# Index scores in row groups and cached value products in column groups, in a two-layer decoder step

## The chip, the core and the metric

The kernel runs on one core of a Trainium2 chip. The metric is the device time of one launch in microseconds. The core has a matrix engine (PE, with its weight loads listed as PEld), a vector engine (DVE), an activation engine (ACT), a general engine (POOL) and a queue engine (SP) that issues most weight loads from memory. Each engine works through its own list of instructions in order and waits for the others by semaphores.

## What is computed

Two layers of a decoder for a prompt of 512 tokens and 8 samples of one token each (520 columns together, D = 1024, all f32). Layer 0 is a short convolution beside an mLSTM, layer 1 is sparse attention; each layer ends in a squared-relu MLP. The change lies in layer 1:

```python
# layer 1, both groups of tokens
isc = einsum('bthe,ble->bthl', qi, kidx) * 32**-0.5          # 4 index heads of 32
isc = einsum('bthl,bth->btl', relu(isc), wi) * 0.5           # mask k_pos <= q_pos
i_val, i_idx = top_k(isc, topk)                              # keys that DSA attends to
# three attention branches over the cache of a sample: selected (s), DSA (d), window (w)
p = masked_softmax(q @ k * 64**-0.5 - slope * dist, mask)
o = einsum('btgrl,blgd->btgrd', p, v)                        # 8 heads, 2 kv groups, 64 wide
```

A sample has 256 cached rows (two pages of 128) and one new row. The samples' attention runs over all 8 heads of a sample at once; the rows of the wrong kv group are dropped when the result is placed.

## The kernel before

Everything lies transposed, features on partitions and tokens along the row. Projections are products in f32r, split into a high part of weights and inputs and two low parts, 48 products of 260 columns to a tile of 128 output features (`split_tile`). Layer 1's input projection has 18 tiles, in the order of `O_NAMES`: misc (with the index keys), kd, vd, qi (index queries), then qd0 to qd3, kc, vc, ks, vs, kw, vw, qn0 to qn3. For each tile ACT drains the bank and rounds the high part of a coming weight; POOL then computes that weight's low part (line 788), four tiles ahead.

**Index scores of the prompt.** After tiles 4, 5 and 6 PE computes the scores of query blocks 3, 2 and 1 (512, 384 and 256 keys). The four index heads of 32 features lie on partitions 0 to 127 of one tile (`big[:, L["qi"]]`). `kiz` holds the keys four times, 512 columns each, zero except in the 32 rows of one head: POOL fills it with zeros (line 911), DVE copies the keys into the four bands of rows (`index_keys`, line 2486). One product of 128 rows per head then gives that head's scores in a bank of its own (banks 4 to 7). ACT takes the relu of each, DVE weighs and adds them (`indexer_scores`, lines 2395 and 2396, then 2399, 2400) and runs the top-k search in steps of 8 keys (`top_keys`, lines 2409 to 2413), 48 steps in all, spread over the tiles that follow. At tile 8 DVE also places the samples' DSA queries (line 2450). The next part begins when DVE has done all steps and drained two banks (line 2522).

**The loop over attention units.** 96 units (query block, pair of heads, branch) run in a pipeline written out by hand, one iteration `t` each: scores on PE for two units at odd `t` (`pair_scores`), reduction on DVE (line 2684), exponent on ACT (line 1904), transposes on PE three iterations later, products with the values (`pair_values`). The samples' attention is woven in: from t = 12 each step `k` has two iterations, `sample_step` and `sample_rest`. Branches s, d and w begin at k = 10, 19 and 28. In each, keys are transposed and multiplied (`cached_keys`, in the first 257 columns of bank 7), scores are softmaxed, weights transposed into `PTs` (two halves of 128 keys, 8 columns for each sample's heads), and then `cached_values` multiplies: in four quarters, two samples each, the cache of values (128 keys by 128) is stationary and the 8 columns of `PTs` move, into columns 192 to 255 of bank 7. The quarters stand at k = base + 8 and base + 9. The last one raises `pvs_mm`; DVE adds the result at `sample_result` (lines 2625, 2627, 2629) and places it two branches at a time (line 2638). The next branch's keys wait for that addition (`pb_ev`), since they share bank 7. `pvs_mm` also lets the ring slot of the cache go, for a coming weight load on SP.

Of the kernel before, what the change touches and what calls it, by code (L numbers as in the profile page):

```python
# [77 lines left out]
def build(nc, x_prompt, x_sample, state_conv, state_C, state_n, state_m, cache_kv, cache_idx, cache_win, page_table,  # L78
# [20 lines left out]
    with ExitStack() as ctx:  # L99
# [39 lines left out]
        def piece(n):  # L139
# [7 lines left out]
            free_b sq_done sum_r mu_ok cen_p y_split x_ready xl_p hid_lo hid_sq u_ok sp_ok outs  # L147
            c_new store_c nnew_ev ucol_ev p_raw p_ok cn_ev z_pool kiz_ok mm_a mm_b cw_ok tm_a
            tm_b tms_ev cmp_mm pvs_mm x_hi xl_v hid_hi stats_mm tin_a tin_b tin xe_v xe_p fg_mm rows_ok h12_mm
# [381 lines left out]
        assert o + 1152 <= KF * T  # L531
        kiz = att[:, 3072:3072 + 2048].rearrange("p (e k) -> p e k", e=4)
        rl = [att[:, 5120 + 512 * i:5632 + 512 * i] for i in range(2)]
# [7 lines left out]
        DdS = room[0:64, o + 3 * LS:o + 4 * LS]  # L541
        o += 4 * LS
        PTs = room[:, o:o + 128].rearrange("p (t c) -> p t c", t=2)
        QI = room[:, o + 128:o + 128 + 256]
# [187 lines left out]
        def _(pool):  # L732
# [175 lines left out]


            pool.wait_ge(sm["xl_v"], len(XL_DVE) * 4)  # L910
            pool.memset(kiz[:, :, :], 0.0).then_inc(sm["z_pool"], 1)

# [68 lines left out]
        def _(pe):  # L981
# [330 lines left out]
            for idx, name in enumerate(O_NAMES):  # L1312
                if idx == 0:
                    head(1, G_IN1)
                if idx >= 4:
                    split_tile(G_IN1 + idx, xh1, xl1, between=selected if idx == 4 else None)
                if idx == 4:
                    pe.wait_ge(sm["sel_ev"], 1)
                if 4 <= idx <= 6:

                    n = idx - 4
                    i = 3 - n
                    g = G_IN1 + Z["qi"]
                    pe.wait_ge(sm["free_a"], g + 1)
                    pe.wait_ge(sm["free_b"], g + 1)
                    pe.wait_ge(sm["kiz_ok"], 4)
                    for e in range(4):
                        if n:
                            pe.wait_ge(sm["isc_r"], 4 * (n - 1) + e + 1)
                        mm(ps[4 + e][:, 0:P * (i + 1)], big[:, L["qi"], P * i:P * i + P],  # L1330
                           kiz[:, e, 0:P * (i + 1)]).then_inc(sm["isc_mm"], 1)
                if idx == 3:

                    pe.wait_ge(sm["free_a"], G_IN1 + 1)
                    pe.wait_ge(sm["free_b"], G_IN1 + 2)
                    for i in range(QT):
                        tr(ps[4][:, 60 * i:60 * i + 60], big[0:60, L["misc"], P * i:P * i + P], 60)
                    tr(ps[5][0:B, 0:60], big[0:60, L["misc"], S:T], 60).then_inc(sm["t1_mm"], 1)
# [37 lines left out]
            def sample_step(k):  # L1376
# [35 lines left out]
                for x, (br, (base, n0, where, q, n)) in enumerate(STEP.items()):  # L1412
# [13 lines left out]
                    if k == base + 8:  # L1426
                        pe.wait_ge(sm["pt_ev"], x + 1)
                        cached_values(cb, 0)
                    if k == base + 9:
                        cached_values(cb, 2)  # L1430

# [7 lines left out]

            def cached_values(cb, quarter):  # L1440

                for b in range(quarter * B // 4, (quarter + 1) * B // 4):
                    for t in range(2):
                        last = mm(ps[7][:, 192 + 8 * b:200 + 8 * b], cb[:, 2 * b + t, P:2 * P],
                                  PTs[:, t, 8 * b:8 * b + 8], start=(b == 0 and t == 0), stop=True)
                return last

            def sample_rest(k):
# [5 lines left out]
                if k == 5:  # L1454
                    compress_cached(10, NT).then_inc(sm["cmp_mm"], 1)
                for base, n0, where, q, n in STEP.values():
                    if k == base + 8:
                        cached_values(cache[where], 1)
                    if k == base + 9:
                        cached_values(cache[where], 3).then_inc(sm["pvs_mm"], 1)  # L1460

# [493 lines left out]
        def _(dve):  # L1955
# [524 lines left out]
            def index_keys():  # L2480

                dve.wait_ge(sm["z_pool"], 1)
                dve.wait_ge(sm["free_a"], G_IN1 + 1)
                dve.wait_ge(sm["free_b"], G_IN1 + 1)
                for e in range(4):
                    dve.tensor_copy(kiz[32 * e:32 * e + 32, e, :], big[0:32, L["misc"], 0:S]).then_inc(sm["kiz_ok"], 1)

# [128 lines left out]
            def sample_result(t):  # L2616

                for x, (br, (base, n0, *_)) in enumerate(STEP.items()):
                    at = START + EVERY * (base + 10) + (3 if br == "w" else 1)
                    acc = ps[7][:, 192:256]  # L2620
                    if t == at:
                        dve.wait_ge(sm["pvs_mm"], x + 1)
                        dve.wait_ge(sm["pt_ev"], x + 1)
                        if br == "s":
                            dve.tensor_copy(oN, acc).then_inc(sm["pb_ev"], 1)
                        if br == "d":
                            dve.tensor_tensor(oD, oD, acc, ALU.add).then_inc(sm["pb_ev"], 1)
                        if br == "w":
                            link(dve.tensor_tensor(oN, oN, acc, ALU.add))
                            link(dve.tensor_reduce(rsN, pbt.rearrange("p (j c) -> p c j", j=6), AX.X, ALU.add))  # L2630
# [98 lines left out]
```

## Time and profile before

| | |
|---|---|
| median of 3 runs | 1440.12 us (1439.23 to 1441.85) |
| profiled execution | 1433.04 us |
| its span, first to last instruction | 1431.2 us |
| PE busy | 1377.2 us, 96% of the span |
| DVE, ACT, POOL busy | 748.7, 505.0, 399.3 us |

The layer that changes runs from about 690 to 1000 us of the span: the input projection up to 812, the loop over units from 816 to 993. A row of a timeline gives start, duration, engine, line and operation, what is written and read, the shape, and how many records were merged; behind it, in brackets, how long the engine had been idle before and who ended that. A product in f32 has two records. The duration of a row of products includes the time in which the last one leaves the array, some 0.15 us that lie under the next one: the step to the next row's start is what it costs.

### The profile page before, as it was taken

The numbers are of one execution on the slowest core, as the hardware profiler recorded it, in microseconds if no ns is written. First come the engines' busy times: TensorE is split into PE (matmuls) and PEld (weight loads), VectorE is DVE, ScalarE is ACT, GpSimd is POOL, SyncE is SP. The second block draws the span as 40 slices with busy tenths as digits, with TensorE's granted clock in tenths as the row PEclk, the third lists the DMA queues.
The fourth block names the chain that finished last, engine by engine and source line by source line (L and its number), as shares of the span: only waits on it lengthen the run. The fifth ranks groups of instructions, "written<-read, shape, count | busy, mean of one in ns | idle before, by whom it ended". The sixth has DMA issues, their size and how long they took to land. (4 is left out here: it accounts for less than half of the span.)

```text
span 1431.2 us, 27596 instructions
## 1 busy us (share of the span) xinstructions
PE 1377.2 (96%) x11337; PEld 1297.7 (91%) x11337; DVE 748.7 (52%) x1375; ACT 505.0 (35%) x1004; POOL 399.3 (28%) x471
## 2 busy tenths in 40 slices
PE   6999998999999999999899999999999999999996
PEld 5999975899999999999889966777999999999996
DVE  3424777577434344343879856454674343343435
ACT  3321224355313023132542366675553032140311
POOL 3014423465101010014743472023662010010102
PEclk9999999999999999999999999999999999999998
DMA  4343170031313131321323226204113313131301
GB/s 155 120 117 109 39 236 6 3 118 48 128 62 118 60 118 60 119 67 45 60 89 60 63 89 207 60 2 118 60 60 118 119 60 118 60 118 62 116 30 60
DMA packets 87196, 123.86 MB, mean 87 GB/s; under 512 B 24438, under 2 KB 42302, under 8 KB 87040
## 3 DMA queue, kind: packets, MB, share of 16 engines
q1 hardware_dynamic: 82048, 107.00, 23.2%
q0 software_dynamic: 5024, 15.10, 3.5%
q8 instruction: 91, 1.49, 0.4%
q14 instruction: 33, 0.27, 0.1%
HBM read 115.62 MB, written 8.57 MB: 87 GB/s over the span
## 5 line engine op out<-in xcount | busy, mean ns | idle before, releaser
L1026 PE MATMUL ps<-xh,ring_lo 128*128 128x260 f32 (+2 forms) x2496 | 503.5, 283 | 1.4 <-ACT big L1594 1.4
L1026 PEld LDWEIGHTS ps<-xh,ring_lo 128*128 128x128 f32 (+2 forms) x2496 | 382.5, 187 | 3.3 <-ACT big L1594 2.3
L1026 PE MATMUL ps<-xl,wr 128*128 128x260 f32 x1568 | 351.3, 283 | 6.2 <-DVE xl L2065 3.9
L1026 PE MATMUL ps<-xh,wr 128*128 128x260 f32 x1568 | 353.6, 284 | 2.5 <-POOL xl L823 1.2
L1026 PEld LDWEIGHTS ps<-xl,wr 128*128 128x128 f32 x1568 | 255.2, 188 | 8.2 <-DVE xl L2065 5.1
L1026 PEld LDWEIGHTS ps<-xh,wr 128*128 128x128 f32 x1568 | 256.2, 188 | 5.0 <-ACT att L1631 1.4
L841 POOL TENSOR_TENSOR att<-att 128x520 f32<-128x520 f32 (+1 forms) x80 | 77.4, 969 | 548.6 <-DVE att L1991 521.5
L1967 DVE TENSOR_TENSOR ring_lo<-ring,wr 128x1024 fp32r<-128x1024 f32 (+1 forms) x144 | 192.1, 1338 | 62.1 <-ACT wr L1594 61.9
L1026 PE MATMUL ps<-hh,wr 128*128 128x260 f32 x1024 | 222.1, 283 | 0.0
L1026 PE MATMUL ps<-hh,ring_lo 128*128 128x260 f32 x1024 | 221.8, 283 | 0.0
L1026 PE MATMUL ps<-hl,wr 128*128 128x260 f32 x1024 | 221.7, 283 | 0.0
L1594 ACT ACTIVATE wr<-ring 128x1024 fp32r<-128x1024 f32 (+1 forms) x162 | 167.4, 1048 | 130.2 <-PE ps L1026 119.9
L1026 PEld LDWEIGHTS ps<-hh,wr 128*128 128x128 f32 x1024 | 164.5, 188 | 0.2 <-issue 0.2
L1026 PEld LDWEIGHTS ps<-hh,ring_lo 128*128 128x128 f32 x1024 | 164.5, 188 | 0.0
L1026 PEld LDWEIGHTS ps<-hl,wr 128*128 128x128 f32 x1024 | 164.0, 188 | 0.0
L1631 ACT ACTIVATE att<-ps 128x260 f32<-128x260 f32 x64 | 24.6, 384 | 304.4 <-PE ps L1026 304.4
L1978 DVE TENSOR_TENSOR xT<-xT,ps 128x260 f32<-128x260 f32 x96 | 37.5, 422 | 162.9 <-PE ps L1026 162.9
L1991 DVE TENSOR_SCALAR att<-ps 128x260 f32<-128x260 f32 x64 | 27.4, 428 | 137.4 <-PE ps L1026 137.4
L1594 ACT ACTIVATE big<-ps 128x260 f32<-128x260 f32 (+6 forms) x104 | 40.3, 402 | 151.3 <-PE ps L1026 134.3
L1026 PE MATMUL ps<-hl,ring_lo 128*128 128x260 f32 (+1 forms) x464 | 93.4, 283 | 0.0
L788 POOL TENSOR_TENSOR ring_lo<-ring,wr 128x1024 fp32r<-128x1024 f32 x18 | 43.2, 2409 | 113.6 <-ACT wr L1594 113.6
L988 PE MATMUL ps<-big 128*64 128x128 f32 (+3 forms) x504 | 67.0, 347 | 4.5 <-DVE small L2684 3.7
(354 smaller groups left out, 1650.0 us busy)
## 6 DMA issues: line engine op xcount, KB each, us to landing
ring<-in_w_up SPq DMA_DIRECT2D x16, 2048.0 KB, 7.8
ring<-in_w_down SPq DMA_DIRECT2D x16, 2048.0 KB, 7.9
ring<-in_w_in_e SPq DMA_DIRECT2D x9, 1024.0 KB, 5.4
ring<-in_w_in_e SPq DMA_DIRECT2D x2, 2048.0 KB, 8.6
ring<-in_w_out_e SPq DMA_DIRECT2D x2, 2048.0 KB, 8.9
ring<-in_w_in_o SPq DMA_DIRECT2D x16, 256.0 KB, 5.0
ring<-in_cache_kv POOLq DMA_DIRECT2D x32, 128.0 KB, 2.5
ring<-in_w_out_o SPq DMA_DIRECT2D x8, 512.0 KB, 8.3
```

Of the source, the lines that this page charges most:

```text
L788: pool.tensor_tensor(w_l, w_raw(u), w_h.bitcast(F32), ALU.subtract).then_inc(sm["w_lo_p"], 1)
L841: pool.tensor_tensor(hid[j % 2][:, cc], rel[j % 2][:, cc], rel[j % 2][:, cc], ALU.mult).then_inc(sm["hid_sq"], 1)
L988: return pe.matmul(out, lhsT, rhs, start=start, stop=stop, skip_group_check=True)
L1026: last = pe.matmul(bank(g, half)[0:width(g), 0:H2], w[:, k, :], x[:, k, cols(half)], start=first, stop=final)
L1594: return act.activation(out, in_, ACT.Copy, scale=scale)
L1631: act.activation(rel[j % 2][:, 0:H2], psA(g)[:, 0:H2], ACT.Relu).then_inc(sm["free_a"], 1)
L1967: dve.tensor_tensor(w_l, w_raw(u), w_h.bitcast(F32), ALU.subtract).then_inc(sm["w_lo"], 1)
L1978: last = (dve.tensor_tensor(x, x, y, ALU.add) if scale is None else dve.scalar_tensor_tensor(x, x, scale, y, ALU.mult, ALU.add))
L1991: dve.tensor_scalar(rel[j % 2][:, H2:T], psB(g)[:, 0:H2], 0.0, None, ALU.max).then_inc(sm["free_b"], 1)
```

## The change

`kiz` becomes one band of 512 columns that holds the keys on all four groups of 32 rows, so the fill of zeros goes with its wait. Each head's product uses only its own 32 rows of queries and keys, in pieces of at most 256 columns, the four heads in turn for each piece. `cached_values` swaps its operands: 32 columns of `PTs` (the 8 of a sample and 24 that follow) are stationary, the values move with 128 columns, and four samples go to four groups of 32 output rows. The result has heads on partitions, so DVE copies it to `cmps` and PE transposes it back into bank 7; only the first 8 of every 32 columns are read.

```diff
-        kiz = att[:, 3072:3072 + 2048].rearrange("p (e k) -> p e k", e=4)
+        kiz = att[:, 6 * T:6 * T + S]
...
-            pool.wait_ge(sm["xl_v"], len(XL_DVE) * 4)
-            pool.memset(kiz[:, :, :], 0.0).then_inc(sm["z_pool"], 1)
...
-                    for e in range(4):
-                        if n:
-                            pe.wait_ge(sm["isc_r"], 4 * (n - 1) + e + 1)
-                        mm(ps[4 + e][:, 0:P * (i + 1)], big[:, L["qi"], P * i:P * i + P],
-                           kiz[:, e, 0:P * (i + 1)]).then_inc(sm["isc_mm"], 1)
+                    for c0 in range(0, i + 1, 2):
+                        c1 = min(c0 + 2, i + 1)
+                        for e in range(4):
+                            if n and not c0:
+                                pe.wait_ge(sm["isc_r"], 4 * (n - 1) + e + 1)
+                            r = slice(32 * e, 32 * e + 32)
+                            last = mm(ps[4 + e][:, P * c0:P * c1], big[r, L["qi"], P * i:P * i + P], kiz[r, P * c0:P * c1])
+                            if c1 == i + 1:
+                                last.then_inc(sm["isc_mm"], 1)
...
-                    if k == base + 9:
-                        cached_values(cb, 2)
...
-            def cached_values(cb, quarter):
-                for b in range(quarter * B // 4, (quarter + 1) * B // 4):
-                    for t in range(2):
-                        last = mm(ps[7][:, 192 + 8 * b:200 + 8 * b], cb[:, 2 * b + t, P:2 * P],
-                                  PTs[:, t, 8 * b:8 * b + 8], start=(b == 0 and t == 0), stop=True)
+            def cached_values(cb, c):
+                for t in range(2):
+                    for j in range(4):
+                        b = 4 * c + j
+                        last = mm(ps[7][32 * j:32 * j + 32, 256 + P * c:256 + P * c + P],
+                                  room[:, PT_AT + 64 * t + 8 * b:PT_AT + 64 * t + 8 * b + 32], cb[:, 2 * b + t, P:2 * P],
+                                  start=(t == 0), stop=(t == 1))
...
                     if k == base + 8:
-                        cached_values(cache[where], 1)
+                        cached_values(cache[where], 1).then_inc(sm["pvs_mm"], 1)
                     if k == base + 9:
-                        cached_values(cache[where], 3).then_inc(sm["pvs_mm"], 1)
+                        pe.wait_ge(sm["pvs_ev"], x + 1)
+                        for c in range(2):
+                            last = tr(ps[7][:, 256 + P * c:256 + P * c + P], cmps[:, P * c:P * c + P], P)
+                        last.then_inc(sm["pvs_t"], 1)
...
-                    dve.tensor_copy(kiz[32 * e:32 * e + 32, e, :], big[0:32, L["misc"], 0:S]).then_inc(sm["kiz_ok"], 1)
+                    dve.tensor_copy(kiz[32 * e:32 * e + 32, :], big[0:32, L["misc"], 0:S]).then_inc(sm["kiz_ok"], 1)
...
-                    at = START + EVERY * (base + 10) + (3 if br == "w" else 1)
+                    at = START + EVERY * (base + 10) + 1
+                    if t == START + EVERY * (base + 9) + 1:
+                        dve.wait_ge(sm["pvs_mm"], x + 1)
+                        dve.tensor_copy(cmps, ps[7][:, 256:512]).then_inc(sm["pvs_ev"], 1)
```

PE at the end of branch s before: column sums (`ident,small 64x128`), the last quarter (`ring 128x8`), a unit's transposes, then the keys of branch d, which wait for DVE's addition.

```order
L988 MATMUL ps<-ident,small 64x128 [waits r_ok,q_te]
L988 MATMUL ps<-ident,small 64x128 x7
L988 MATMUL ps<-ring 128x8 x4
L984 MATMUL ps<-ident,att 128x128 [waits q_te,q_e]
L984 MATMUL ps<-ident,att 128x128 x2
L984 MATMUL ps<-ident,cbuf 128x128 [waits bt_ev,pb_ev]
L984 MATMUL ps<-ident,cbuf 128x128 x3
```

The same place after:

```order
L986 MATMUL ps<-ident,small 64x128 [waits r_ok,q_te]
L986 MATMUL ps<-ident,small 64x128 x7
L982 MATMUL ps<-ident,small 128x128 [waits pvs_ev]
L982 MATMUL ps<-ident,small 128x128
L982 MATMUL ps<-ident,att 128x128 [waits q_te,q_e]
L982 MATMUL ps<-ident,att 128x128 x2
L982 MATMUL ps<-ident,cbuf 128x128 [waits bt_ev,pb_ev]
L982 MATMUL ps<-ident,cbuf 128x128 x3
```

The last quarter has given way to two transposes with a wait for DVE's copy; all eight-column products stand earlier now, as two halves.

DVE at the result of branch w before: `ISA` with a shape is a unit's reduction, L2662 and L2670 end a job, L2629 to L2631 add up the samples' result and L2638 places it.

```order
L2662 TENSOR_TENSOR ymix<-ymix,ps 128x4x128 [waits of_mm]
L2684 ISA att,small<-small,ps 128x256 [waits q_t,q_mm]
L2684 ISA small 128x1
L2684 ISA att,small<-small,ps 128x256 [waits q_t,q_mm]
L2684 ISA small 128x1
L2629 TENSOR_TENSOR small<-small,ps 128x64 [waits pt_ev,pvs_mm]
L2630 TENSOR_REDUCE small<-big 128x64 [waits dve_step]
L2631 TENSOR_TENSOR small<-small 128x64 [waits dve_step]
L2684 ISA att,small<-small,ps 128x384 [waits q_t,q_mm,dve_step]
L2684 ISA small 128x1
L2638 COPY ymix<-small 64x4x8 x2
```

The same place after:

```order
L2672 TENSOR_TENSOR ymix<-ymix,ps 128x4x128 [waits of_mm]
L2639 TENSOR_TENSOR small<-small,ps 128x64 [waits pvs_t]
L2640 TENSOR_REDUCE small<-big 128x64 [waits dve_step]
L2641 TENSOR_TENSOR small<-small 128x64 [waits dve_step]
L2694 ISA att,small<-small,ps 128x256 [waits q_t,q_mm,dve_step]
L2694 ISA small 128x1
L2648 COPY ymix<-small 64x4x8 x2
L2694 ISA att,small<-small,ps 128x256 [waits q_t,q_mm]
L2694 ISA small 128x1
```

The three linked operations and the two copies stand two units earlier in DVE's list, ahead of the reductions of units 90 and 91.

## Rows read from the trace of the kernel before

**Rows 1.** Stretches: us, busy by engine (PE, PEld, DVE, ACT, POOL), clock, DMA.
```profile
700.00:812.50 112.50, 110.76 (x877) 106.38 (x876) 98.12 (x232) 39.74 (x74) 53.33 (x42) 1.00 0.26 67
...
830.00:834.00 4.00, 2.11 (x14) 1.51 (x13) 3.75 (x12) 2.08 (x5) 2.38 (x4) 0.86 0.06 12
834.00:840.00 6.00, 6.00 (x35) 4.41 (x34) 1.08 (x6) 2.70 (x10) 6.00 (x10) 0.53 0.00 1
840.00:980.00 140.00, 137.31 (x1303) 97.79 (x1301) 75.37 (x282) 96.80 (x300) 37.25 (x51) 1.00 0.33 96
```
**Rows 2.** Timeline of PE, the three blocks of index scores.
```profile
730.03 3.60 PE L988 MATMUL ps<-att,big 128*128 128x512 f32 x8
...
739.22 2.74 PE L988 MATMUL ps<-att,big 128*128 128x384 f32 x8
...
747.54 1.89 PE L988 MATMUL ps<-att,big 128*128 128x256 f32 x8
```
**Rows 3.** Timeline of PE, products in row and column groups, and waits.
```profile
816.14 1.13 PE L988 MATMUL ps<-big 64*128 64x256 f32 x8
817.20 1.04 PE L984 MATMUL ps<-ident,big 128*8 128x128 f32 x8
818.53 1.00 PE L988 MATMUL ps<-big 64*128 64x128 f32 x4 [0.29 <-DVE small L2684]
...
833.52 0.79 PE L988 MATMUL ps<-big 64*128 64x128 f32 x2 [1.89 <-DVE small L2684]
...
864.05 1.06 PE L988 MATMUL ps<-ring,small 128*32 128x256 f32 x12
865.04 0.55 PE L984 MATMUL ps<-ident,att 128*128 128x128 f32 x3
...
957.72 0.92 PE L988 MATMUL ps<-big 64*128 64x256 f32 x8
```
**Rows 4.** Timeline of DVE, input projection.
```profile
716.56 5.94 DVE L2486 COPY att<-big 32x512 f32<-32x512 f32 x4
...
741.57 2.20 DVE L2395 TENSOR_SCALAR big<-att,small 128x384 f32<-128x384 f32 x1 [0.95 <-ACT att L1845]
...
752.37 0.35 DVE L2395 TENSOR_SCALAR big<-att,small 128x256 f32<-128x256 f32 x1
...
769.98 0.99 DVE L2412 TENSOR_SCALAR big<-big 128x512 f32<-128x512 f32 x1
...
774.90 2.22 DVE L2450 TENSOR_SCALAR small<-big 64x8 f32<-64x8 f32 x8
...
816.49 1.29 DVE L2522 COPY big<-ps 128x512 f32<-128x512 f32 x2
```
**Rows 5.** Timeline of POOL, input projection.
```profile
714.39 1.82 POOL L911 MEMSET att<- 128x2048 f32 x1 [1.48 <-DVE xl L2065]
...
741.16 2.39 POOL L788 TENSOR_TENSOR ring_lo<-ring,wr 128x1024 fp32r<-128x1024 f32 x1 [6.82 <-ACT wr L1594]
...
768.29 2.40 POOL L788 TENSOR_TENSOR ring_lo<-ring,wr 128x1024 fp32r<-128x1024 f32 x1 [3.35 <-ACT wr L1594]
774.05 2.41 POOL L788 TENSOR_TENSOR ring_lo<-ring,wr 128x1024 fp32r<-128x1024 f32 x1 [3.35 <-ACT wr L1594]
```
**Rows 6.** Timeline of PE, two of four quarters of branch s; waits for DVE.
```profile
900.87 0.96 PE L988 MATMUL ps<-ring 128*128 128x8 f32 x8
...
908.88 1.06 PE L988 MATMUL ps<-ring 128*128 128x8 f32 x8
...
910.66 0.66 PE L984 MATMUL ps<-ident,cbuf 128*128 128x128 f32 x4 [0.34 <-DVE small L2625]
...
980.90 0.92 PE L988 MATMUL ps<-big 64*128 64x256 f32 x6 [0.78 <-DVE small L2684]
```
**Rows 7.** Timeline of DVE, results of branches s and w.
```profile
904.77 0.69 DVE L2670 TENSOR_TENSOR ymix<-ymix,ps 128x512 f32<-128x512 f32 x1 [1.46 <-ACT ymix L1594]
...
910.38 0.23 DVE L2625 COPY small<-ps 128x64 f32<-128x64 f32 x1
...
978.81 1.44 DVE L2638 COPY ymix<-small 64x32 f32<-64x32 f32 x2
```

More of the change, by code:

```diff
@@ L147, in build @@
             free_b sq_done sum_r mu_ok cen_p y_split x_ready xl_p hid_lo hid_sq u_ok sp_ok outs
-            c_new store_c nnew_ev ucol_ev p_raw p_ok cn_ev z_pool kiz_ok mm_a mm_b cw_ok tm_a
+            c_new store_c nnew_ev ucol_ev p_raw p_ok cn_ev kiz_ok pvs_ev pvs_t mm_a mm_b cw_ok tm_a
             tm_b tms_ev cmp_mm pvs_mm x_hi xl_v hid_hi stats_mm tin_a tin_b tin xe_v xe_p fg_mm rows_ok h12_mm
@@ L542, in build @@
         o += 4 * LS
+        PT_AT = o
         PTs = room[:, o:o + 128].rearrange("p (t c) -> p t c", t=2)
@@ L1455, in sample_rest @@
                     compress_cached(10, NT).then_inc(sm["cmp_mm"], 1)
-                for base, n0, where, q, n in STEP.values():
+                for x, (base, n0, where, q, n) in enumerate(STEP.values()):
                     if k == base + 8:
-                        cached_values(cache[where], 1)
+                        cached_values(cache[where], 1).then_inc(sm["pvs_mm"], 1)
                     if k == base + 9:
-                        cached_values(cache[where], 3).then_inc(sm["pvs_mm"], 1)
+                        pe.wait_ge(sm["pvs_ev"], x + 1)
+                        for c in range(2):
+                            last = tr(ps[7][:, 256 + P * c:256 + P * c + P], cmps[:, P * c:P * c + P], P)
+                        last.then_inc(sm["pvs_t"], 1)
             def compressed_step(t):
@@ L2480, in index_keys @@
             def index_keys():
-                dve.wait_ge(sm["z_pool"], 1)
                 dve.wait_ge(sm["free_a"], G_IN1 + 1)
@@ L2618, in sample_result, with by_sample @@
                 for x, (br, (base, n0, *_)) in enumerate(STEP.items()):
-                    at = START + EVERY * (base + 10) + (3 if br == "w" else 1)
-                    acc = ps[7][:, 192:256]
+                    at = START + EVERY * (base + 10) + 1
+                    if t == START + EVERY * (base + 9) + 1:
+                        dve.wait_ge(sm["pvs_mm"], x + 1)
+                        dve.tensor_copy(cmps, ps[7][:, 256:512]).then_inc(sm["pvs_ev"], 1)
+                    def by_sample(o):
+                        return o.rearrange("p (c j h) -> p c j h", c=2, j=4)
+                    acc = ps[7][:, 256:512].rearrange("p (c j h) -> p c j h", c=2, j=4)[:, :, :, 0:NH]
                     if t == at:
-                        dve.wait_ge(sm["pvs_mm"], x + 1)
-                        dve.wait_ge(sm["pt_ev"], x + 1)
+                        dve.wait_ge(sm["pvs_t"], x + 1)
                         if br == "s":
-                            dve.tensor_copy(oN, acc).then_inc(sm["pb_ev"], 1)
+                            dve.tensor_copy(by_sample(oN), acc).then_inc(sm["pb_ev"], 1)
                         if br == "d":
-                            dve.tensor_tensor(oD, oD, acc, ALU.add).then_inc(sm["pb_ev"], 1)
+                            dve.tensor_tensor(by_sample(oD), by_sample(oD), acc, ALU.add).then_inc(sm["pb_ev"], 1)
                         if br == "w":
-                            link(dve.tensor_tensor(oN, oN, acc, ALU.add))
+                            link(dve.tensor_tensor(by_sample(oN), by_sample(oN), acc, ALU.add))
                             link(dve.tensor_reduce(rsN, pbt.rearrange("p (j c) -> p c j", j=6), AX.X, ALU.add))
```

## The prediction

> **What bounds the kernel now.** I read the page first, then the waits, then stretches and timelines around the three places that the diff touches. In the layer that changes PE is busy 110.8 of 112.5 us, and later 137.3 of 140 [rows 1], so time taken out of PE's queue is worth its length unless PE then meets an engine that is not early enough. Two places matter. From 700 to 812 us (the input projection of the odd layer) DVE is busy 98.1 of the 112.5 us [rows 1]: it runs the top-k steps without a break and ends them at 816.46, drains two banks [rows 4], and only then does PE get its first scores read: it waits 0.29 us at 818.53 [rows 3]. There PE and DVE arrive together, so a gain on PE alone ends there. After that, in the loop over attention units (818 to 990), PE leads; its waits are 0.2 to 0.8 us each, apart from one of 1.89 us behind which the clock fell to its lower level (1.2 of 2.4 GHz): a mean of 0.86 and 0.53 of full speed in two stretches of 4 and 6 us [rows 1, 3], some 3.4 us lost (4 x 0.14 + 6 x 0.47).
>
> **Index scores.** Before, each block takes four products with 128 contraction rows and 512, 384 or 256 columns: 3.60, 2.74 and 1.89 us [rows 2]. The steps are 0.86, which is four products of 128 columns, so the columns cost 3.44, 2.58 and 1.72, together 7.74; the remaining 0.17 lies under the next tile. After, four products with 32 rows each go to four row groups, in pieces of at most 256 columns: 8, 8 and 4 of them. Two row groups side by side are in the trace: two rounds of 256 columns (8 records) start at 816.14 and the next work at 817.20, so 1.06 us [rows 3]; a round of 256 is 0.43 of it, as for a single product, so the partner is free. Four row groups are not in the trace. Four column groups are: six products of 256 columns, two rounds, take 0.99 (864.05 to 865.04) [rows 3], where six in turn would need 6 x 0.43 = 2.6. Bounds: four in turn cost the 7.74 of now plus the way in (0.3 lost); four at once 1.06, 0.85 (one round with half the columns: 0.21 less) and 0.63, plus 0.1 each for changing the array's shape, an estimate from the 0.13 by which 0.99 exceeds two rounds: 2.85. I take the latter: 4.9 us saved on PE, 2.3 of it in the first block.
>
> What speaks against it: the number of stationary loads grows from 24 to 40 (two to an f32 product). The rows show that loads of different row groups overlap: with two of the four pairs at 128 columns instead of 256, the eight records at 957.72 take 0.92 against 1.13 at 816.14 [rows 3]; that 0.21 is two rounds at half length, which loads in turn would not allow. The Trainium skill (TensorE: Matmul & The Clock Gate, section LDWEIGHTS) has a load cost its columns, some 107 ns for 128, whatever the rows, so that small row groups save nothing there; by it, with loads in turn, the blocks would cost an estimated 40 x 0.107 + 0.3 = 4.6 and save 3.1. The same page (Part 3) lists a factor of 3.07 for four row tiles of 512 columns, which would make 2.5 of 7.74.
>
> **What that gain meets.** DVE's chain must move too. Its index sums begin with the first block's scores, which ACT reads only after it has drained a tile and rounded a weight, and that is as late after as now. In the second block DVE idles 0.95 and then its first operation lasts 2.20 at 741.57, where a like one alone takes 0.35 [rows 4]: it ends at 743.77, just behind POOL's operation 741.16 + 2.39 = 743.55 [rows 5]. So it is POOL that holds it, and POOL's operation follows ACT, which follows PE's tile. With PE 2.3 earlier that end comes 2.3 earlier. Further on the same holds for 0.99 at 769.98 (POOL until 770.69) and the eight small ones of 2.22 at 774.90 (POOL until 776.46) [rows 4, 5]: PE's side, and POOL with it, is then 4.9 earlier, DVE 2.3 to 2.8, so POOL's operations are over when DVE comes. The first then takes about 0.46 (0.35 for 256 columns, scaled), the eight some 0.8 (what ran after POOL's end took 0.66): 0.5 and 1.4 more. DVE's top-k ends 2.3 + 0.5 + 1.4 = 4.2 earlier. Bounds: 1 (the idle alone) and 4.9. PE would be there 4.9 earlier, so it waits about 1.0 instead of 0.29, and the place yields 4.2.
>
> The removed fill of zeros (1.82 us on POOL at 714.39) yields nothing: POOL's next operation waits for ACT in any case, and DVE's four copies of the keys start at 716.56, behind DVE's own drain and later than the fill's end at 716.21 [rows 4, 5].
>
> **Value products.** Each branch now has four quarters of four products with the cache stationary and 8 columns moving: 0.96 or 1.06 for 8 records, 0.81 to 0.91 to the next start [rows 6], 3.45 a branch. After, two halves of eight products, 32 columns stationary and 128 moving, in four column groups: two rounds of 128 columns. By the row at 864.05 that is 0.99 - 0.43 = 0.56 plus 0.1 for the way in: 0.66 each. Then two transposes, 0.37 by the three in 0.55 at 865.04 [rows 3]. 1.7 a branch, so 1.75 to 1.8 less on PE; all three 5.3. DVE gets a copy of 128x256 out of PSUM, about 0.4 each (an estimate: the drains of 128x512 at 816.49 are two in 1.29 [rows 4]); it idles 1.46 ahead of 904.77 [rows 7], which hides it.
>
> The new waits: DVE's copy waits for the products of two units earlier, and behind it stand the next units' reductions; PE's transposes wait for the copy, and behind them stand the next unit's transposes. In the first branch DVE would copy behind its 0.69 us at 904.77 [rows 7], so at about 905.9; PE comes to the transposes at 908.9 - 1.2: near 2 us of slack. The wait should cost nothing.
>
> Not all of the 5.3 arrives. First branch: PE resumes at 910.66 when DVE has the result, at 910.38 to 910.61 [rows 6, 7], and that stands at the end of PE's column sums, ACT's copy and DVE's product, none of which gets shorter. What is saved ahead of it (0.15, 0.25 and 0.81 of the first three quarters) counts, 1.2; the last quarter's 0.6 turns into wait. Second branch: no such chain, but DVE's addition must follow its two reductions: 1.5. Third: the result moves two units ahead, so the copies of 1.44 at 978.81, beside a POOL operation, and PE's 0.78 behind them at 980.90 [rows 6, 7] change place; without POOL they are short, but DVE's three linked operations now stand before two reductions: 1.6. The weights' load that waits for the products may start some 4 us earlier; PE does not wait for it now, so nothing.
>
> **Sum.** 4.2 + 1.2 + 1.5 + 1.6 = 8.5 us. The profiled execution took 1433.04 (span 1431.2), which would become 1424.5; the timed runs have a median of 1440.12, 7.1 more, for work outside these places, so the same 8.5 gives **1431.6**.
>
> **Rivals.**
> - DVE keeps the index gain. For: it is busy 87% up to 812 [rows 1] and runs without idle; its three held operations depend on how POOL falls, and new collisions can come. Against: the three releases above. The place then yields 1 instead of 4.2: 1434.8, less if the loop also gives less. Chance 0.15.
> - The change does not do what it says: row groups of 32 run in turn, or two at a time, or their loads do. In turn: nothing at the index, 1435.8. Two at a time: 2.0, 1.6 and 1.2 for the blocks, 2.9 saved, about 2.8 at DVE's end: 1433.0. Loads in turn, at 0.10 each by the 8 records in 0.81 [rows 6]: 40 x 0.10 + 0.3 = 4.3, 3.4 saved, about 3: 1432.8. Against: the two and the four groups [rows 3]. Chance 0.07.
> - The clock falls once more: PE's wait at the loop's start grows to 1.0 and the loop gets thinner. One fall cost 3.4 [rows 1]: 1435.0. Against: from 840 to 980 it stayed at full speed beside 2.7 us without PE [rows 1]. The opposite, that the present fall goes, gives 1428.2. Chance 0.08 for the first.
> - Slower: the hand-over between PE and DVE. If DVE comes to its copy only after the units that PE must feed, PE stands at the transposes until DVE has gone through a pair of units, 4 to 4.5 us, three times, 13 in all, against 8.5: 1444.6. It decides from (8.5 + 2.9) / 3 = 3.8 us a branch. Against: DVE's work ahead of the copy is done by 905.5, 3.4 before PE's last quarter at 908.88 [rows 6, 7]. Chance 0.06.
>
> **How the numbers follow.** Forecast 0.64, rivals as above. A run of this kernel tells a change from none at about 0.2%, 2.9 us, so at 1437.2. The forecast's own range is 1428 to 1435; the first three rivals lie between 1433 and 1437, the best case (4.9 + 5.3 + 0.8 and no fall of the clock, 3.4) is 1425.7. I give 1428 to 1438. Faster: 0.64 and most of the first three (0.19): 0.83; same 0.10; slower 0.07.
>
> **What would show it.** Right: the three index blocks take about 1.2, 0.95 and 0.75 on PE; DVE's operations at 741, 770 and 775 take about 0.9, 0.5 and 0.8; top-k ends 4 earlier and PE's wait before the third unit is near 1.0; halves of 0.66; no wait of PE on DVE's copies. Wrong: index blocks of 2 us or more; a top-k end that has moved 1 us; waits of 1 us or more before the transposes; a second stretch with a mean clock near 0.5.

## The result, and the profile after

The changed kernel took 1427.89 us (median of 6 runs, 1422.34 to 1431.72) against 1440.88 for the kernel before, run beside it (6 runs, 1439.23 to 1441.85); ratio 0.9903, interval 0.9883 to 0.9923. The forecast was 1431.6, its range 1428.0 to 1438.0: the direction is right, and the time lies 0.1 us under the range, with a gain of 13 us where 8.5 were forecast. The two profiled executions, both at a mean granted clock of 0.994, differ by less: 1433.04 and 1422.86 us, 10.2. So there are two questions: what the 10.2 consists of, and where the rest of the 13 comes from.

First the stretches of the changed kernel (columns as in [rows 1]).
```profile
700.00:812.00 112.00, 110.31 (x930) 107.34 (x929) 98.81 (x243) 43.41 (x82) 53.30 (x45) 1.00 0.26 67
...
828.00:832.00 4.00, 3.58 (x23) 2.88 (x24) 1.96 (x8) 1.91 (x7) 4.00 (x7) 0.53 0.00 0
832.00:842.00 10.00, 9.73 (x72) 6.39 (x70) 3.65 (x12) 5.97 (x20) 10.00 (x17) 0.85 0.19 51
842.00:978.00 136.00, 130.60 (x1318) 90.15 (x1314) 74.97 (x284) 97.81 (x300) 34.18 (x42) 1.00 0.37 105
```
PE is still busy nearly throughout, and the fall of the clock at the loop's start is there as in [rows 1], at the same cost by the clock: 4 x 0.47 + 10 x 0.15 = 3.4 us. Then PE's timeline, the index blocks and the way into the loop.
```profile
729.17 1.15 PE L986 MATMUL ps<-att,big 32*128 32x256 f32 x16
...
736.20 0.94 PE L986 MATMUL ps<-att,big 32*128 32x256 f32 x16
...
743.01 0.71 PE L986 MATMUL ps<-att,big 32*128 32x256 f32 x8
...
813.43 1.00 PE L986 MATMUL ps<-big 64*128 64x128 f32 x4 [0.69 <-DVE small L2694]
...
828.42 0.80 PE L986 MATMUL ps<-big 64*128 64x128 f32 x2 [1.89 <-DVE small L2694]
```
The blocks are about a third as long as in [rows 2], and four row groups do run at once. The first block starts 0.86 us earlier than before, ahead of anything that was changed (PE's first work of all, which waits for the input, starts at 11.86 instead of 12.72): that much of the 10.2 lies between the two executions and not between the kernels. From that start to the third unit it is 84.26 us, against 818.53 - 730.03 = 88.50 [rows 2, 3]: the place yields 4.2. DVE and POOL there:
```profile
739.73 0.96 DVE L2400 TENSOR_SCALAR big<-att,small 128x384 f32<-128x384 f32 x1
...
766.89 0.43 DVE L2417 TENSOR_SCALAR big<-big 128x512 f32<-128x512 f32 x1
...
771.24 0.79 DVE L2455 TENSOR_SCALAR small<-big 64x8 f32<-64x8 f32 x8
...
811.39 1.29 DVE L2526 COPY big<-ps 128x512 f32<-128x512 f32 x2
```
```profile
738.06 2.40 POOL L789 TENSOR_TENSOR ring_lo<-ring,wr 128x1024 fp32r<-128x1024 f32 x1 [4.64 <-ACT wr L1599]
...
762.79 2.41 POOL L789 TENSOR_TENSOR ring_lo<-ring,wr 128x1024 fp32r<-128x1024 f32 x1 [3.35 <-ACT wr L1599]
768.54 2.41 POOL L789 TENSOR_TENSOR ring_lo<-ring,wr 128x1024 fp32r<-128x1024 f32 x1 [3.35 <-ACT wr L1599]
```
The three held operations of [rows 4] are 0.96, 0.43 and 0.79 instead of 2.20, 0.99 and 2.22. The first still ends just behind POOL (738.06 + 2.40 = 740.46); the other two come when POOL is through. The value products on PE, branch s and the end of w:
```profile
896.10 0.64 PE L986 MATMUL ps<-ring 128*32 128x128 f32 x16
896.68 0.33 PE L982 MATMUL ps<-ident,big 128*128 128x128 f32 x1
...
899.04 0.65 PE L986 MATMUL ps<-ring 128*32 128x128 f32 x16
899.61 0.33 PE L982 MATMUL ps<-ident,big 128*128 128x128 f32 x1
...
902.73 0.44 PE L982 MATMUL ps<-ident,small 128*128 128x128 f32 x2
903.01 0.49 PE L982 MATMUL ps<-ident,att 128*128 128x128 f32 x3
904.48 0.66 PE L982 MATMUL ps<-ident,cbuf 128*128 128x128 f32 x4 [0.98 <-DVE small L2635]
...
965.73 0.41 PE L982 MATMUL ps<-ident,att 128*128 128x128 f32 x2 [0.29 <-DVE ymix L2672]
...
973.51 0.66 PE L986 MATMUL ps<-big 128*64 128x128 f32 x8 [0.78 <-ACT big L1599]
```
A half costs 0.58 to the next start, the two transposes 0.28, without a wait ahead of them. What each branch yields is read between waits of PE that both kernels have, before and then after:
```profile
897.40 0.88 PE L988 MATMUL ps<-att,big 128*64 128x128 f32 x12 [0.15 <-ACT att L1594]
...
925.35 0.88 PE L988 MATMUL ps<-att,big 128*64 128x128 f32 x12 [0.15 <-ACT att L1594]
...
959.06 0.66 PE L988 MATMUL ps<-att,big 128*64 128x128 f32 x8 [0.42 <-ACT att L1594]
960.03 1.09 PE L988 MATMUL ps<-ident,small 128*64 128x128 f32 x16 [0.31 <-ACT big L1594]
...
984.96 1.09 PE L988 MATMUL ps<-ident,small 128*64 128x128 f32 x16 [0.84 <-ACT att L1594]
```
```profile
892.53 0.88 PE L986 MATMUL ps<-att,big 128*64 128x128 f32 x12 [0.15 <-ACT att L1599]
...
919.17 0.88 PE L986 MATMUL ps<-att,big 128*64 128x128 f32 x12 [0.16 <-ACT att L1599]
...
951.23 0.66 PE L986 MATMUL ps<-att,big 128*64 128x128 f32 x8 [0.42 <-ACT att L1599]
952.20 1.09 PE L986 MATMUL ps<-ident,small 128*64 128x128 f32 x16 [0.32 <-ACT big L1599]
```
Branch s goes from 897.40 to the keys at 910.66 [rows 6], and now from 892.53 to 904.48: 1.3 us less. Branch d (925.35 to 959.06, 919.17 to 951.23) is 1.7 shorter, branch w (960.03 to 984.96, 952.20 to 975.00) 2.1. That answers the first question: 0.86 at the start, 4.2 and 5.1 at the two places, less 0.2 because the fall of the clock begins a little earlier (from PE's longest wait to the next one, at 842.20 and 837.33, it is 8.68 and 8.91 us), are the 10.0 by which the spans differ. The wait for the result of branch s grew from 0.34 [rows 6] to 0.98. The wait of 0.78 for DVE at 980.90 [rows 6] is gone; one of the same length, for ACT, stands in its place at 973.51. DVE:
```profile
899.78 0.69 DVE L2680 TENSOR_TENSOR ymix<-ymix,ps 128x512 f32<-128x512 f32 x1 [1.46 <-ACT ymix L1599]
900.51 0.43 DVE L2626 COPY small<-ps 128x256 f32<-128x256 f32 x1
...
904.20 0.22 DVE L2635 COPY small<-ps 128x64 f32<-128x64 f32 x1
...
967.24 0.39 DVE L2648 COPY ymix<-small 64x32 f32<-64x32 f32 x2
```
The new copy ends at 900.94, 1.8 us before PE's transposes at 902.73; the copies that took 1.44 beside POOL [rows 7] take 0.39.

### The profile page after: what moved, and what is told of

The parts are those of the page before. It is cut to its first block and busy times, and to the rows that moved or that the text cites. A ratio compares the mean times of both kernels' runs of the same rounds, so it can differ in the third digit from the quotient of the medians.

```text
span 1421.2 us, 27641 instructions
## 1 busy us (share of the span) xinstructions
PE 1366.7 (96%) x11359; PEld 1287.3 (91%) x11359; DVE 745.3 (52%) x1378; ACT 504.6 (36%) x1004; POOL 397.1 (28%) x470
```

## Experiments

Theory A: the change saves about 9 us of work, as forecast and where forecast, and the rest is TensorE's clock, which falls in some runs and not in others. Theory B: the change itself saves 13 us.

**The kernel before again, and each part alone.** The first edit is none; the second takes the index part of the diff, the third the value part (the third uses one semaphore for two of the new events).

> The kernel before, unchanged, to see the granted clock of each of its timed runs. Theory A (the change saves about 9 us of work, and what the medians show beyond that is that runs differ in how often the clock falls): its runs are spread over the mean clocks 0.994, 0.991 and 0.988 as those of the changed kernel were (1422.3 to 1422.9, 1427.3 to 1428.9, 1431.7 us), most of them below 0.994, and a run at 0.994 takes about 1433 us, one at 0.988 about 1441. Theory B (the profiled execution of before was an odd one, and the change itself saves 13 us in every run): all its runs are near 1440 us, also those at 0.994.

> Only the index scores are changed (four row groups); the value products are those of before. Theory A: the place yields 4.2 us, so at equal mean clock 4 to 4.5 us less than before (1428.8 us at clock 0.994). Theory B (the index part yields more than its place shows, because units after it start earlier against their transfers): 6 us or more. Rival C (DVE keeps the gain): 1 us.

> Only the value products are changed (four column groups, result turned back); the index scores are those of before. Theory A: the trace of the changed kernel has 1.3, 1.6 and 2.1 us in the three branches, so at equal mean clock 4.9 us less than before (1428.1 us at 0.994); the sum of this and of the index part gives the whole at equal clock, about 9 us. Theory B: more than the 9 us together, up to 13.

Measured, by mean granted clock of a run (number of runs): the kernel before 0.994: 1432.5 (3), 0.991: 1434.8 (4), 0.988 and 0.989: 1439.6 (5), so one kernel spreads over 9 us, and in all its runs of this study over 13 (1428.57 to 1441.44). Its median here is 1435.37 (12 runs), where another 30 runs of the same kernel beside it have 1439.04. The six runs of the first comparison lay between 1439.2 and 1441.9, its slow end; of 72 later runs beside other kernels 30 are as slow, and why all six were is not shown. Theory B falls here. Index alone: 1427.8 at 0.994 (2 runs), 4.7 less than 1432.5, a little over what A has; ratio 0.9981 (0.996 to 1.0002), so the medians alone don't show it. Values alone: 1427.9 at 0.994 (one run), 4.6 less; ratio 0.9958 (0.9936 to 0.998). At 0.988, with more runs (35 of the kernel before in all, 5 and 6 of the parts), it is 3.8 and 5.2 less than 1440.2. The traces say it more sharply. PE's timeline with the index part alone:
```profile
733.25 1.15 PE L985 MATMUL ps<-att,big 32*128 32x256 f32 x16
...
817.52 1.00 PE L985 MATMUL ps<-big 64*128 64x128 f32 x4 [0.70 <-DVE small L2684]
```
From the first block to the third unit it is 817.52 - 733.25 = 84.27 us: 4.2 less than before, as with both parts. With the value part alone the distances between the waits shown above are 11.94, 32.05 and 22.79 us in the branches s, d and w, again 1.3, 1.7 and 2.1 less than before. Together 4.2 + 5.1 = 9.3.

**Is it POOL that held DVE?** In the changed kernel the products of the second and third block are run three times; a score is signalled after the last time:
```
-  for c0 in range(0, i + 1, 2):
+  reps = 1 if n == 0 else 3
+  for rep in range(reps):
+      for c0 in range(0, i + 1, 2):
...
```


> The changed kernel with the products of the second and third index block each run three times (same operands, same result), which brings these two blocks on PE near their length of before (0.94 and 0.71 become about 2.7 and 1.9) and leaves the first short. Theory A (what DVE gained behind these blocks is that POOL's operations, which follow PE's tiles, were over when DVE came): POOL's operations at 762.8 and 768.5 come about 3 us later, DVE's operation at 766.9 is held again (0.43 becomes about 1.2), its eight small ones at 771.2 too (0.79 becomes about 2.4), and the top-k steps end 2.0 to 2.5 us later than in the changed kernel. Rival (DVE's operations became short for another reason, such as the fill of zeros that is gone or the new layout of the keys): they stay at 0.43 and 0.79 and the top-k steps end where they do. PE reaches the third unit about 2 us later in either case, so the time alone does not tell.

Measured: the blocks became 2.25 and 1.58, so PE was 2.2 us late and not 3. DVE, and under it POOL (the first block starts 6.00 us later in this run, so all times are 6.0 later):
```profile
772.88 0.80 DVE L2419 TENSOR_SCALAR big<-big 128x512 f32<-128x512 f32 x1
777.60 2.21 DVE L2457 TENSOR_SCALAR small<-big 64x8 f32<-64x8 f32 x8
```
```profile
770.99 2.41 POOL L789 TENSOR_TENSOR ring_lo<-ring,wr 128x1024 fp32r<-128x1024 f32 x1 [3.34 <-ACT wr L1601]
776.74 2.41 POOL L789 TENSOR_TENSOR ring_lo<-ring,wr 128x1024 fp32r<-128x1024 f32 x1 [3.34 <-ACT wr L1601]
```
DVE starts the first at the same place as in the changed kernel (766.89 + 6.0), but POOL is in it until 773.40, and it ends at 773.68; the eight small ones begin at 777.60 and get through only behind 779.15. 0.43 and 0.79 became 0.80 and 2.21, and the top-k steps end 1.8 us later, 0.37 + 1.42; the sizes are somewhat under those expected, as PE was less late. The rival falls. No run moves POOL alone, but the traces of both kernels point the same way: two of the four copies of the keys (32x512) take 0.42 and the two that begin beside POOL 2.5.

**Does the order of the row groups matter?**
```
-  for c0 in range(0, i + 1, 2):
-      for e in range(4):
+  for e0 in (0, 2):
+      for c0 in range(0, i + 1, 2):
+          for e in (e0, e0 + 1):
...
```


> The changed kernel with the index products in another order: row groups 0 and 1 alternate until their scores are done, then 2 and 3, so at most two row groups have work at a time. Theory A (row groups of 32 rows run side by side as far as the order lets them, and the place goes by PE until DVE's chain ends next): blocks of about 2.0, 1.7 and 1.2 us against 1.15, 0.94 and 0.71, the second block starts 0.85 us later after the first, PE's wait before the third unit is near 0.3 to 0.7, and that unit starts 1.0 to 1.6 us later than in the changed kernel. Rival (the order does not matter, since the queue runs ahead): the blocks stay as they are.

PE's timeline:
```profile
735.41 1.16 PE L986 MATMUL ps<-att,big 32*128 32x256 f32 x16
...
742.46 0.95 PE L986 MATMUL ps<-att,big 32*128 32x256 f32 x16
...
749.29 0.71 PE L986 MATMUL ps<-att,big 32*128 32x256 f32 x8
```
No difference: 1.16, 0.95, 0.71, and from the first block to the third unit 84.31 us against 84.26. I had expected 2.0, 1.7 and 1.2, so theory A was wrong and the rival came out. The four records that signal a finished score (third, fourth, seventh and eighth product in the program) are the last of the sixteen to start, at 736.17 to 736.20 in the block that begins at 735.41, so products of row groups 2 and 3 start before earlier ones of 0 and 1.

**Where the clock falls.** Eight products that nobody reads, in PE's longest wait of the loop, in the changed kernel and in the one before:
```
+  if u == 10 and g == 1 and c0 == k0:
+      for _ in range(8):
+          mm(ps[7][:, 384:512], ident[:, :], ones[:, :])
```


> The changed kernel, and eight products of 128 columns whose result nobody reads put into PE's queue ahead of its longest wait in the loop (1.89 us at 828.4, behind which the clock fell to its lower level from 828.23 to 835.06). Theory A: the products take 1.7 us of the wait, the clock does not fall there, and 3.4 us are gained at the same number of other falls: 1419.4 us in a run at the highest mean clock, which rises to about 0.996; the spread of the runs shrinks by about that, if the fall there is one of those by which runs differ. Rival: the fall has another cause than the wait; it stays, and the time is that of the changed kernel or up to 0.2 us more.

> The kernel before, and the eight products that nobody reads ahead of its longest wait in the loop (1.89 us at 833.5), as was tried on the changed kernel. Theory A (the fall of the clock there is a cost of its own, 3 to 6 us, which the change neither makes nor removes): the median comes down by about 3 us, to 1434 to 1437; runs without any fall take about 1428.5 us at a mean clock of 0.997, 9 us more than the changed kernel with the same eight products (1419.4). Rival (the change itself makes falls rarer, and the eight products do nothing for the kernel before): more than half of the runs stay at 0.987 to 0.989 and 1437 to 1441 us.

The changed kernel with them: median 1425.90 (7 runs, 1419.44 to 1429.19), ratio 0.9936 (0.9909 to 0.9963). Its profiled run had no fall between 15 and 1408 us, a mean clock of 0.997 and 1419.44 us; the wait is gone, and from the third unit to the wait at 837.33 it took 3.1 us less. But six of seven runs still had falls elsewhere. In the kernel before the median came to 1433.12 (12 runs), with 5 of 12 still at 0.988; ratio 0.9989 (0.9963 to 1.0015), so by itself this is inconclusive. Its two runs at 0.997 took 1428.8 and 1429.6, 9.3 and 10.1 more than the changed kernel's one, as theory A has it. The next one fills two waits of the even layer too:
```
+  if j == 0 and h in (0, 3):
...
+      keep_busy(1, 9 if h == 0 else 7)
   pe.wait_ge(sm["p_ok"], QT * h + j + 1)
```


> The kernel with the eight products in the wait at 828, and products that nobody reads also in front of the two longest waits of the even layer's attention (nine ahead of the 2.18 us at 207.7, seven ahead of the 1.68 us at 248.0), the places where two of the traces so far show the clock falling. Theory A (falls begin behind such waits, and they alone make runs of one kernel differ by up to 13 us): more runs reach a mean clock of 0.997, none falls under 0.993, and the median comes to about 1420 to 1422 us. Rival (the falls come from elsewhere, the thin work of the loop from 816 or 971, or they come at any place): the spread stays as with the one place filled, 0.989 to 0.997 and a median near 1425.

Median 1425.87 (6 runs): 1419.5 and 1420.6 at 0.996 and 0.997, and four at 0.991 near 1426.3, so the rival's median and not that of theory A. The stretches of a run at 0.991:
```profile
810.00:815.00 5.00, 4.22 (x32) 2.97 (x31) 4.20 (x13) 3.13 (x9) 2.19 (x4) 1.00 0.08 15
815.00:828.60 13.60, 13.60 (x71) 11.45 (x71) 3.81 (x13) 4.42 (x15) 5.47 (x10) 0.50 0.07 15
```
13.6 us at the lower level, begun behind the wait of 0.7 us ahead of the third unit. That wait alone does not decide it: five other traces of the changed kernel have it without this fall, and with the lengthened blocks a fall of the same length (823.63 to 837.28) stands behind a wait of only 0.29. So three more products go into that wait (`(2, 0): 3` beside `(10, 1): 8`), and for comparison the same four fills into the kernel before:

> The kernel with products that nobody reads in three waits (207.7, 248.0, 828), and three more in the wait of 0.70 us ahead of the third unit (813.4), since the last trace shows a fall that begins at 815, behind that wait and with products of 16 columns after it. Theory A (that wait starts this fall): most runs reach 0.996 or 0.997 and the median comes to 1419 to 1421 us. Rival (it is the thin work from 811 to 828 itself, transposes and products of 16 columns, and not a wait): the spread stays, 1419.5 to 1427, and the median near 1425.5.

> The kernel before with the same products that nobody reads in the same four waits; ahead of the third unit they cost up to 0.4 us here, as the wait there is 0.29 us and not 0.70. Question: of the traces with the old value products two of four show a fall at 971 to 975, of those with the new ones none of nine. Theory A (the thin old value products, 8 columns at a time, let the clock fall there, so part of what the medians show beyond 9 us is the change's own): the four fills leave that fall; a part of the runs, a quarter or more, stays at about 0.994 to 0.995 and 1432 us, the rest is at 0.997 and 1428.7. Theory B (all falls come from the four waits, and the old value products bring none): nearly all runs are at 0.996 or 0.997 and 1428 to 1430 us, 9 more than the changed kernel with the four fills (1420.1).

The changed kernel with four fills: median **1420.13** (6 runs, 1419.25 to 1422.05), five of them at 0.997, as theory A of that run has it; ratio 0.9883 (0.9855 to 0.9912). It is the fastest kernel here, and the spread of 11 us (1420.8 to 1431.9 without fills) is down to 3. Its stretches:
```profile
204.00:216.00 12.00, 11.56 (x60) 7.63 (x59) 6.29 (x15) 2.67 (x8) 2.82 (x5) 1.00 0.70 259
244.00:262.00 18.00, 17.23 (x105) 13.21 (x104) 15.73 (x17) 6.96 (x15) 5.14 (x8) 1.00 0.03 8
810.00:842.00 32.00, 31.15 (x261) 22.99 (x261) 19.24 (x68) 20.66 (x62) 22.47 (x38) 1.00 0.11 28
```
The kernel before with four fills: 1430.24 (7 runs, 1428.62 to 1434.37), six of seven at 0.996 or 0.997; ratio 0.9948 (0.9928 to 0.9968). With nearly all falls out of the way the change is worth 10.1 us by the medians and 9.4 by the lowest runs. The two traces, without a fall from 22 to 1408 us, give the same size: from the first block to PE's second wait in the loop (829.07 and 823.46) it is 98.97 and 94.80 us, 4.2 less, and the branches are 1.3, 1.7 and 2.1 shorter, 9.3 in all. The three products ahead of the third unit cost nothing in the kernel before either, where those 98.97 us are 98.99 without them. So theory A at the head of this section holds for the size. Of the last two theories B came out: one run in seven, at 0.991, is left for the thin products. What the three products did for the changed kernel rests on six runs (five at 0.997) against six (one at 0.997, one at 0.996).

**Do the falls come less often with the change?**

> The changed kernel, unchanged, for the distribution of its runs. Of 42 runs of the kernel before, 1 had a mean clock of 0.997, 7 of 0.994, 11 of 0.991 or 0.992, and 23 of 0.987 to 0.989, with a median near 1439. Theory A (the change saves about 9 us at equal clock and does not alter how often the clock falls): spread between 0.988 and 0.997, a median between 1425 and 1431 us, 1422.6 at 0.994 and 1431 at 0.988. Theory B (the change also makes falls rarer): most runs at 0.991 and above, median under 1427.

> The changed kernel once more, unchanged, in one call with the kernel before and with the two kernels above: 12 runs so far had mean clocks of 0.994 (3), 0.993 (1), 0.991 (7) and 0.988 (1), against 53 runs of the kernel before of which 32 were under 0.990. Theory A (that difference is chance; the change does not alter the falls): half of the new runs are under 0.990 and the median is above 1429 us. Theory B (in the changed kernel the falls are rarer or shorter): at most a fifth are under 0.990 and the median stays at 1427 to 1428.5 us.

Medians 1428.00 (6 runs) and 1428.61 (7 runs), ratios 0.9923 (0.9907 to 0.9939) and 0.9928 (0.9898 to 0.9958). The first lies between its theories: all six runs at 0.991 or above, but the median not under 1427. The second is nearer to B, with one run of seven under 0.990. All 20 runs of the changed kernel whose clock is known have a median of 1427.9 and a mean clock of 0.9915, two under 0.990; 87 of the kernel before have 1439.0, 0.9899, and 52 under 0.990. So it is hardly chance alone. Four more traces of the two kernels, unchanged:

> The kernel before, unchanged, for its trace: more than half of its runs have a mean clock under 0.990, and no trace of such a run is there yet. Theory A (falls of the same places, each as long in both kernels, more of them by chance): falls of 6.8 and 3.4 us at about 209 and 253 and of 6.8 us at about 833. Theory B (in the kernel before the falls themselves are longer or at more places): a fall of 10 us or more at the loop's start, or one at 971.

> As the one above, a second look at the kernel before: A, falls at 209, 253 and 833 of 6.8, 3.4 and 6.8 us; B, 10 us or more at the loop's start, or one at 971.

> As the one above, a third look at the kernel before: A, falls at 209, 253 and 833 of 6.8, 3.4 and 6.8 us; B, 10 us or more at the loop's start, or one at 971.

> The changed kernel, unchanged, a fourth trace of it. In the three so far the fall at the loop's start lasts 6.8 us each time, and none stands at 971. Theory B expects that again; A expects 10 us or more, or one at 971, as often as in the kernel before.

1440.93, 1439.77 and 1440.70 us before, 1427.14 after. B came out in all four: falls that begin at 975.19 and 976.56 in the first two, one of 10.2 us at the loop's start in the third, and 6.8 us there and none behind it in the changed kernel. All the traces, mean granted clock by stretch:

| kernel (traces) | 200 to 262 | 810 to 850 | 950 to 990 |
|---|---|---|---|
| before (5) | 1.00, 1.00, 0.89, 0.89, 0.92 | 0.91, 0.87, 0.96, 0.96, 0.83 | 1.00, 0.96, 0.87, 0.96, 1.00 |
| index part alone | 0.94 | 0.83 | 0.96 |
| before, one fill; four fills | 0.94; 1.00 | 1.00; 1.00 | 1.00; 1.00 |
| values part alone | 0.92 | 0.83 | 1.00 |
| changed (4) | 1.00, 1.00, 0.92, 0.92 | 0.91 in all | 1.00 in all |
| changed, other index blocks (2) | 0.92, 0.92 | 0.83, 0.91 | 1.00 in both |
| changed, one, three, four fills | 1.00 in all | 1.00, 0.83, 1.00 | 1.00 in all |

Falls at 200 to 262 come in either kernel. Long ones at the loop's start do too: 10.2 us or more in two traces of the kernel before, in that of the index part alone, and with the new value products in three. Those at 950 to 990 stand in four of the eight traces with the old value products and in none of ten with the new ones. The longest of these, in a trace of the kernel before (stretches, then PE's timeline):
```profile
972.00:975.20 3.20, 3.20 (x30) 2.87 (x30) 0.69 (x1) 1.36 (x4) 0.00 (x0) 1.00 0.00 0
975.20:985.50 10.30, 10.30 (x57) 7.88 (x55) 3.67 (x12) 3.21 (x10) 0.00 (x0) 0.50 0.27 64
```
```profile
973.46 0.96 PE L988 MATMUL ps<-ring 128*128 128x8 f32 x8
974.27 0.42 PE L984 MATMUL ps<-ident,att 128*128 128x128 f32 x2
974.62 2.61 PE L988 MATMUL ps<-big 64*128 64x256 f32 x20
```
PE is busy throughout, and the clock falls 0.9 us behind a quarter of 8 columns, of the kind that the change replaces. In all four traces the fall begins 1.4 to 1.7 us after the start of this same quarter, the last of branch w. These four falls last 20.5 us together, so 3.4 in the mean of the six traces with the old value products and no fill; the falls between 200 and 850 us last 15.9 in the mean there and 16.1 in the seven such traces with the new ones. At half speed 3.4 us cost an estimated 1.7 a run, about what the medians show beyond the 9.3. That speaks for the thin products as the cause of the difference. It is a matter of eighteen traces, not of a run that switches this fall alone; four traces with the old products don't have it, and with four fills elsewhere it also kept away in six of seven runs of the kernel before, by their clock. What decides it stays open.

## Why the prediction was wrong, and what of it held

- **Index blocks: right.** Forecast about 1.2, 0.95, 0.75; measured 1.15, 0.94, 0.71. The first block has sixteen loads, which in turn, at 0.10 each by [rows 6], would alone take 1.6 us; with its products it takes 1.15. So loads of different row groups overlap (the sixteen load records, 0.18 us each, cover 0.7 us). The Trainium skill (TensorE: Matmul & The Clock Gate, section LDWEIGHTS) has a load cost its columns whatever the rows, by which sixteen in turn are an estimated 1.7 us; the 1.15 says that this price is not paid in turn here.
- **DVE ends the place: right.** 4.2 forecast, 4.2 measured, with held operations of 0.96, 0.43 and 0.79 (forecast 0.9, 0.5, 0.8), and with the lengthened blocks two of them are held again as POOL's operations move. The 0.46 that stands behind the 0.5 can't be worked out from the row that it names (0.35 for 256 columns is 0.70 for 512 in proportion); that 0.43 came out was luck in part. PE waits 0.69 instead of the forecast 1.0: its side came out 0.3 later than assumed.
- **Value products: a term mis-sized.** On PE a branch now takes 2 x 0.58 + 0.28 = 1.44 and not 1.7: the 0.1 added to each half for the way in was not there (0.56 + 0.02), and the 0.37 for the transposes was two thirds of a duration with its tail, where the step to the next start counts. s and d came out as forecast (1.3 and 1.7 against 1.2 and 1.5), the wait of s grew by 0.64, as forecast. w gave 2.1 and not 1.6: the three linked operations that were to eat part of the gain cost PE little; its one wait for DVE there is 0.29, and the next are for ACT. The places together gave 9.3 where 8.5 were forecast.
- **The hand-over costs nothing: right.** The copy is 1.8 us early; no wait at the transposes. The slower rival is out.
- **The clock: the step that failed.** No fall was added in the profiled run, and the one of the loop stayed. But "7.1 more, for work outside these places, so the same 8.5 gives 1431.6" did not hold. In the forecast's terms, 1433.04 - 8.5 + 7.1 = 1431.6 became 1433.04 - 10.2 + 5.0 = 1427.9: the 7.1 came out as 5.0 (1427.89 - 1422.86), and of the 1.7 more in the profiled execution 0.9 lies ahead of the change and 0.8 in the value products. The 7.1 us between the profiled execution and the median of three runs were not work: they were falls of the clock, whose number and length differ from run to run (of all runs of the kernel before whose clock is known, 35 at 0.988 average 1440.2 us and 10 at 0.994 average 1432.35, so 7.8 between them), and they don't carry over to another kernel's runs. Three runs that agree within 3 us had hidden a spread of 13, and the range began at 1428 although the prediction's own best case was 1425.7.
- **The rest of the 13 us.** The saved work is 9.3 by the traces. The remainder of the medians goes with the mean clock, 0.9915 against 0.9899: 0.0016 of 1430 us, an estimate of 2.3. 9.3 + 2.3 = 11.6, where the medians of all runs differ by 11.1. By runs alone the work is not placed as well: at one mean clock the kernels differ by 9.8 us at 0.994 (10 and 3 runs), 7.1 at 0.991 (19 and 12) and 8.5 at 0.988 (35 and 1). In the first comparison the six runs of the kernel before were as slow as those at 0.988 (their own clocks are not on record), hence 13. Why the changed kernel's runs have the higher mean clock is not shown by a run; the falls at the end of branch w fit in size.

## What to carry to other kernels

When the profiled execution and the timed runs of one kernel differ by more than they scatter, look at the mean clock of every run before the difference is carried over as a constant: here each 0.001 was worth some 1.3 us in the kernel before. A wait of PE of 1 to 2 us can cost more than its length: behind the 1.89 us of the loop the fall of the clock cost 3.4 more, and products that nobody reads, put into it and three other waits, took the falls away in eleven of thirteen runs of the two kernels, at no price that the traces show. And when PE gets faster, ask which engine's operations fall on each other next: the three DVE operations that POOL holds for less long became 1.24, 0.56 and 1.43 us shorter, 3.2 of the 4.2 us at the index scores.

## What the hardware showed that I had not expected

- Products of different row groups start out of the program's order: the blocks take 1.15, 0.94 and 0.71 us in one order and 1.16, 0.95 and 0.71 in the other.
- A TENSOR_SCALAR of DVE that begins beside POOL's TENSOR_TENSOR (128x1024) ends just behind it (0.43 became 0.80, and eight in a row of 0.79 became 2.21), while the top-k steps beside it keep their 0.69.
- A wait of only 0.7 us, with products of 16 columns behind it, was followed in one trace by 13.6 us at the lower clock level; with three more products in that wait five of six runs were at 0.997, as the trace without a fall is. In four traces the clock fell with PE busy throughout, each time behind the same quarter of 8-column products.
